# A hybrid encoder layer on eight cores: each core's 64 tokens taken as 32 from each half of the sequence

## The chip, the cores and the metric

The kernel runs on the 8 cores of one Trainium2 chip, cores 0 to 3 on one die and 4 to 7 on the other. Each core runs the same program on its own data and writes only its own rows of the output; there is no exchange between cores. The metric is the device time of the slowest core in microseconds. Engines are named as in the profile: PE (TensorE; PEld its weight loads), DVE (VectorE), ACT (ScalarE), POOL (GpSimd) and SP (SyncE, which here only issues DMAs).

## The reference

One layer of 512 tokens and width 1024, in float32. First a mixer of eight forgetting-attention heads ("fox": causal, with cumulated log forget gates) and eight differential-attention heads (chunk-causal in chunks of 64, with a relative bias), then a layer of single-neuron experts chosen by product keys, then a gate. Cut to what matters:

```python
n = rms_norm(h)
qf, kf, vf, f_logit, qd, kd, vd = split(n @ w_in)
# fox: keys up to the query's own position
logit = qf . kf * fox_scale + C[t] - C[s]          # C = cumsum(log_sigmoid(f_logit + b_f))
o_f = softmax(where(key_pos <= qpos, logit, NEG_INF)) @ vf
# diff: keys up to the end of the query's chunk of 64
smap = lambda q, k: softmax(where(chunk_causal, q . k * diff_scale + bias, NEG_INF))
o_d = rms_norm((smap(qd1, kd1) - lam * smap(qd2, kd2)) @ vd) * (1 - lambda_init)
h += concat(o_f, o_d) @ w_out
# experts: 8 heads, two key halves, top 16 of 16 x 16 sums
q = rms_norm(h) @ w_query
idx, g = top16(top16(q1 . k1) + top16(q2 . k2)), softmax of the best
h += sum over the 128 choices of a token: gelu(n . expert_in[idx]) * g * expert_out[idx]
h += sigmoid(rms_norm(h) @ w_gate) * (p @ w_ple)
```

Each of the 512 tokens chooses 128 of 16384 experts, and each expert is one row of 8 KB (in and out vectors together).

## The kernel before

Each core holds all 512 tokens (four tiles of 128, rolled so that its own 64 are the last ones) and computes keys and values of all of them, but queries, attention, experts and gate only for its own 64 tokens. These are two groups of 32 (GROUPS, GROUP). With 32 tokens in four quarters of the 128 partitions, a step treats two heads' halves at once.

**Projections.** The 16 units (UNITS) are four token tiles of fox values, four pairs of fox keys, four pairs of diff keys and four token tiles of diff values. A unit is eight chunks (wide_chunk) of three matmuls of 512 columns, since each float32 operand is split in a high and a low part (w_hi, w_lo; nT_hi, nT_lo). The weights come as 16 blocks; SP loads one into a ring of three (load_block), ACT makes its high part (high_part), POOL its low part (low_part; the first four are DVE's).

**Attention.** A score tile (tile_scores) is 128 rows of query-and-head against 512 keys. The 12 tiles of all 64 own tokens are placed among the units by a table on PE: scores, then DVE's masked maximum (score_max), ACT's exponential, DVE's diagonal of inverse sums (weight_diag), PE's turning of the weights (turn_weights), DVE's copy (weights_out) and PE's product with the values (times_values). The relative bias goes through two DRAM buffers, rel_rows and rel_skew.

**Out-projection and choice.** project_out adds to the residual h; h_ps counts the groups for which it is done. Four query steps (query_step(k), 64 matmuls each in the trace) multiply the normed tokens with a quarter of w_query (2.1 MB each); turn_query and query_scores make the scores against the sub keys, and choose(k) on DVE takes the best 16 and their indices (idx). All four query steps and choose(0) and choose(1) come ahead of the experts; choose(2) and choose(3) stand at picks 10 and 24.

**Picks.** There are 64 picks (PICKS), 32 for each group; a pick is one gather of 128 rows of 8 KB (1.049 MB), an indirect DMA that POOL issues. For each, DVE forms the dot products (expert_dot) and, after ACT's gelu, the weights (expert_spread), and PE adds the weighted rows (the matmuls counted by summed). Gather j goes into slot j % RING and waits until pick j - RING is summed. RING is 11: five slots (first_ring), four that lie over the split tokens (turned_ring) and two over query weights (query_ring), so the last six wait for all query steps (qy_ps).

**End.** When the last pick is summed, the second group's gates follow, and the output is stored. The first group's gates and the product with w_ple run in the pick loop. SP loads w_query, w_p, p_sbT and w_g (w_g_early and w_g_late, 4.2 MB together) ahead of the gathers.

Of the kernel before, what the change touches and what calls it, by code (L numbers as in the profile page):

```python
# [7 lines left out]
ALU = mybir.AluOpType  # L23
# [17 lines left out]
TILES = SEQ // P  # L41
CHUNKS = D // P
# [3 lines left out]
PAIRS = HEADS // 2  # L46
FOX_WIDTH = HEADS * HEAD
BUCKETS = 32
MAX_DIST = 128
REL_COLS = SEQ + OWN  # L50
SKEW = OWN * (REL_COLS + 1)
# [7 lines left out]
QUERY_BYTES = CHUNKS * 4 * KEY_DIM * 4  # L59
# [3 lines left out]
FIRST_RING, LATE_RING = 5, 6  # L63
RING = FIRST_RING + LATE_RING
# [6 lines left out]
UNITS = TILES + 2 * PAIRS + TILES  # L71
K_UNIT = TILES
VD_UNIT = TILES + 2 * PAIRS
BLOCKS = 16
K_BLOCK, VD_BLOCK = 4, 12
RAW_RING, SPLIT_RING = 3, 5
DVE_BLOCKS = (0, 1, 2, 3)
P_RING = 4
LOW_AT = 32


IDENT, MEAN64, MEAN32, SAME, IDENT2, IOTA = 0, 128, 256, 384, 512, 576
CONST_COLS = 592


def slot(b):

    return (b - BLOCKS) % SPLIT_RING - 1 if (b - BLOCKS) % SPLIT_RING else SPLIT_RING - 1


def units_of_block(b):

    if b < K_BLOCK:
        return TILES - 1
    return K_UNIT + b - K_BLOCK if b < VD_BLOCK else UNITS - 1


def blocks_of_unit(u):

    if u < K_UNIT:  # L100
        return range(0, K_BLOCK)
    return [u] if u < VD_UNIT else range(VD_BLOCK, BLOCKS)


def layer(nc, x, x_own, consts, own_masks, rows8, cols, mix_row, peer_rows, lambdas, b_f, bucket_hot, rel_table,
          w_blocks, w_forget, w_q, w_out, w_query, sub_keys, experts, w_gate, w_proj, p_t, out,
          rel_rows, rel_skew):
    with ExitStack() as whole:
# [3 lines left out]
        at = [(nc.sbuf_base + 31) // 32 * 32]  # L112
# [8 lines left out]
        def sb_at(name, shape, offset, end, dtype=F32):  # L121

            size = int(np.prod(shape[1:])) * 4
            assert offset + size <= end, (name, offset + size - end)
            return nc.alloc_sbuf_tensor_at(name, shape, dtype, offset=offset)
# [7 lines left out]
        ident4 = con[:, SAME:SAME + GROUP]  # L133
        h = sb("h", [P, GROUPS, QUARTER_D])
        peer_row = sb("peer_row", [P, QUARTER_D])
        col = sb("col", [P, 24])
        QF_G, KF_G, QD_G, KD_G, SUB_G = 0, 1, 2, 3, 4
        OWN_G = (8, 16)
        small = sb("small", [P, 72])
        ssq, ln_ms, rstd = small[:, 0:4], small[:, 4:8], small[:, 8:12]  # L140
        lam, c_col = small[:, 12:20], small[:, 20:24]
        top, shift0, shift = small[:, 24:36], small[:, 36:40], small[:, 40:52]
        own_ssq, own_ln, own_rstd = small[:, 52:56], small[:, 56:60], small[:, 60:64]
        eps, sign = small[:, 64:65], small[:, 65:66]
        first_ssq, first_eps = small[:, 66:67], small[:, 67:68]
        total = sb("total", [P, 12])
        inv = sb("inv", [P, 12])


        early_at = at[0]  # L150
        w_query0 = sb("w_query0", [P, CHUNKS, 2, 2 * KEY_DIM])
        early_end = at[0]
        fz = sb_at("fz", [HEADS, 6, SEQ], early_at, early_end)

        k_parts = sb_at("k_parts", [P, 2, SEQ], early_at, early_end, F32R)
        q_high = sb_at("q_high", [P, 2, PAIRS, P], early_at + 2 * SEQ * 4, early_end, F32R)
# [1550 lines left out]
```

## Time and profile before

| | us |
|---|---|
| median of 3 runs | 408.49 (406.76 to 409.09) |
| profiled execution: its span on the slowest core (core 2) | 414.8 |
| the same execution: span on core 6 | 405.3 |
| median span of cores 0 to 3, clock 0.709 | 413.5 |
| median span of cores 4 to 7, clock 0.766 | 402.3 |

Of the profiled execution the page has the span and no other time. PE is busy for 285.5 us of the 414.8 (69%), DVE 215.7 (52%), POOL 128.0 (31%), ACT 104.0 (25%); the DMA queues moved 106.06 MB, of which 67.11 by the gathers' queue. In the chain of work that ended last DMA has 39% and PE 38%. Most rows below are of core 6: a timeline's row gives the start in us from the span's start, the duration, the engine and line, what was written and read, how many instructions are grouped, and in brackets how long the engine had been idle and what ended that.

### The profile page before, as it was taken

To read this page: it belongs to the slowest core of one execution; us is meant where nothing else is said; L and a number is where in the kernel's file an instruction comes from. 1 tells how busy PE (TensorE), PEld (TensorE's weight loads), DVE (VectorE), ACT (ScalarE), POOL (GpSimd) and SP (SyncE) were. 2 spreads that over 40 slices of the span, in tenths; PEclk is the share of its full clock that TensorE was granted. 3 is DMA by queue.
4 is the path that set the end of the run, shared out by engine and by line. 5 is a ranking of instruction groups with operands and counts; after the bars stand their busy time and mean duration, and the time that the engine had idled before them with its cause. 6 is when DMAs were issued, how large, how long until landed. Compare 5 with 4: busy or idle time off the path is not lost.

```text
span 414.8 us, 5021 instructions; the slowest of 8 cores (398.4 to 414.8 us)
## 1 busy us (share of the span) xinstructions
PE 285.5 (69%) x1892; PEld 159.9 (39%) x1892; DVE 215.7 (52%) x548; ACT 104.0 (25%) x234; POOL 128.0 (31%) x102
## 2 busy tenths in 40 slices
PE   5899969499999999998984718541534343333565
PEld 2687447376667788754532101100001000000222
DVE  1872584156554444012738997449844544544542
ACT  4740304213545641012114221121102300000023
POOL 3020331846335500000450725451542432421000
PEclk9999988678877888888875555555555555555779
DMA  6969879921231237969799999999999999999960
GB/s 195 249 179 308 269 158 239 400 84 52 77 125 52 47 156 277 283 256 307 239 290 328 342 344 338 347 338 344 336 316 339 342 347 340 344 330 341 339 203 27
DMA packets 21161, 106.06 MB, mean 256 GB/s; under 512 B 3409, under 2 KB 4177, under 8 KB 12434
## 3 DMA queue, kind: packets, MB, share of 16 engines
q0 software_dynamic: 9360, 67.11, 47.9%
q1 hardware_dynamic: 11778, 38.64, 29.8%
q8 instruction: 15, 0.25, 0.2%
q14 instruction: 8, 0.07, 0.0%
HBM read 105.46 MB, written 1.46 MB: 258 GB/s over the span
## 4 chain that ended last, share of the span: by engine, by line
DMA 39%; PE 38%; issue 11%; DVE 7%; POOL 4%; ACT 1%; SPq 0%; POOLq 0%; DVEq 0%; ACTq 0%
DMA turned_ring<-in_experts,idx 21%; DMA query_ring<-in_experts,idx 17%; PE banks L746 7%; PE banks L585 4%; PE banks L589 4%; PE banks L586 4%; PE banks L579 3%; PE banks L581 2%; PE banks L580 2%; PE banks L649 2%; PE banks L902 2%; POOL w_lo L479 2%; DMA w_raw<-in_w_blocks 2%; PE banks L659 1%; POOL turned_ring L520 1%
## 5 line engine op out<-in xcount | busy, mean ns | idle before, releaser
L520 POOL DMA_INDIRECT first_ring<-in_experts,idx x30 | 33.9, 1130 | 104.1 <-DVE idx L1489 52.8
L902 PE MATMUL banks<-first_ring,spread 128*32 128x256 f32 x240 | 31.1, 610 | 45.1 <-DVE spread L1551 45.0
L1541 DVE CUSTOM_DVE_ANT_0 first_ring<-x_dup,first_ring 128x1024 f32<-128x1024 f32 x30 | 36.6, 1223 | 27.6 <-DMA first_ring<-in_experts,idx 27.6
L479 POOL TENSOR_TENSOR w_lo<-w_raw,w_hi 128x1024 fp32r<-128x1024 f32 x12 | 28.8, 2407 | 62.4 <-ACT w_hi L921 62.4
L902 PE MATMUL banks<-turned_ring,spread 128*32 128x256 f32 x192 | 24.9, 616 | 31.6 <-DVE spread L1551 31.6
L1074 ACT ACTIVATE act_z<-z 128x1 f32<-128x1 f32 x64 | 12.8, 202 | 131.4 <-DVE z L1541 131.3
L1541 DVE CUSTOM_DVE_ANT_0 turned_ring<-x_dup,turned_ring 128x1024 f32<-128x1024 f32 x24 | 29.3, 1222 | 26.6 <-DMA turned_ring<-in_experts,idx 26.6
L520 POOL DMA_INDIRECT turned_ring<-in_experts,idx x23 | 27.1, 1180 | 30.7 <-PE banks L902 21.7
L902 PEld LDWEIGHTS banks<-first_ring,spread 128*32 128x32 f32 x240 | 5.9, 137 | 68.8 <-DVE spread L1551 68.1
L579 PE MATMUL banks<-nT_hi,w_hi 128*128 128x512 f32 x64 | 30.7, 479 | 0.0
L585 PE MATMUL banks<-w_hi,nT_hi 128*128 128x512 f32 x64 | 28.5, 445 | 2.3 <-POOLq L487 2.3
L580 PE MATMUL banks<-nT_lo,w_hi 128*128 128x512 f32 x64 | 28.7, 448 | 0.0
L581 PE MATMUL banks<-nT_hi,w_lo 128*128 128x512 f32 x64 | 28.5, 446 | 0.0
L902 PE MATMUL banks<-query_ring,spread 128*32 128x256 f32 x80 | 10.8, 634 | 25.2 <-DVE spread L1551 25.2
L586 PE MATMUL banks<-w_lo,nT_hi 128*128 128x512 f32 x64 | 27.1, 423 | 0.0
L589 PE MATMUL banks<-w_hi,nT_lo 128*128 128x512 f32 x64 | 27.1, 423 | 0.0
L902 PEld LDWEIGHTS banks<-turned_ring,spread 128*32 128x32 f32 x192 | 5.2, 142 | 51.2 <-DVE spread L1551 49.9
L1551 DVE TENSOR_SCALAR spread<-con,act_z,g_all 128x32 f32<-128x32 f32 x64 | 19.0, 296 | 1.7 <-ACT act_z L1074 1.6
L1541 DVE CUSTOM_DVE_ANT_0 query_ring<-x_dup,query_ring 128x1024 f32<-128x1024 f32 x10 | 12.3, 1227 | 14.2 <-DMA query_ring<-in_experts,idx 14.2
L921 ACT CAST w_hi<-w_raw 128x1024 fp32r<-128x1024 f32 x16 | 16.3, 1038 | 6.0 <-DMA w_raw<-in_w_blocks 6.0
L520 POOL DMA_INDIRECT query_ring<-in_experts,idx x10 | 11.0, 1103 | 20.1 <-PE banks L902 19.2
L579 PEld LDWEIGHTS banks<-nT_hi,w_hi 128*128 128x128 f32 x64 | 14.4, 225 | 5.6 <-issue 2.6
(219 smaller groups left out, 512.0 us busy)
## 6 DMA issues: line engine op xcount, KB each, us to landing
w_raw<-in_w_blocks SPq DMA_DIRECT2D x16, 512.0 KB, 7.2
wq_sb<-in_w_q SPq DMA_DIRECT2D x4, 1024.0 KB, 9.3
w_o<-in_w_out SPq DMA_DIRECT2D x2, 2048.0 KB, 22.7
w_query<-in_w_query SPq DMA_DIRECT2D x2, 2048.0 KB, 7.7
w_query_late<-in_w_query SPq DMA_DIRECT2D x2, 2048.0 KB, 10.5
w_g_early<-in_w_gate SPq DMA_DIRECT2D x1, 2560.0 KB, 18.9
rel_bias<-rel_skew SPq DMA_DIRECT2D x2, 1024.0 KB
x_sb<-in_x SPq DMA_DIRECT2D x3, 512.0 KB, 8.1
```

Of the source, the lines that this page charges most:

```text
L479: nc.gpsimd.tensor_tensor(w_lo[:, s, :], w_raw[:, b % RAW_RING, :], w_hi[:, s, :].bitcast(F32), ALU.subtract).then_inc(lo_made, 1)
L520: nc.gpsimd.indirect_dma_start(out=gathered_rows(j, 0, 2 * D), out_offset=None, in_=experts, in_offset=bass.IndirectOffsetOnAxis(ap=idx[:, ...
L579: nc.tensor.matmul(own, hi, nT_hi[:, c, :], start=first, stop=False)
L580: nc.tensor.matmul(own, hi, nT_lo[:, c, :], start=False, stop=False)
L581: t = nc.tensor.matmul(own, lo, nT_hi[:, c, :], start=False, stop=last)
L585: nc.tensor.matmul(own, n_h, hi, start=first, stop=False)
L586: nc.tensor.matmul(own, n_h, lo, start=False, stop=False)
L589: t = nc.tensor.matmul(own, n_l, hi, start=False, stop=last)
L746: t = nc.tensor.matmul(banks[quarter(r), bank, at_col:at_col + width], stationary(c), weight(c, r), start=(c == first), stop=(c == last))
L902: t = nc.tensor.matmul(banks[quarter(r), Y_BANKS[j // GROUP_PICKS], 0:QUARTER_D], spread[:, j % 2, :], gathered_rows(j, D + r * QUARTER_D, ...
L1541: nc.vector.tensor_tensor_reduce(out=rows_in, in0=x_dup[j // GROUP_PICKS][:], in1=rows_in, scale=1.0, scalar=0.0, op0=ALU.mult, op1=ALU.ad ...
L1551: nc.vector.tensor_scalar(spread[:, j % 2, :], ident4, act_z[:, j:j + 1], g_all[:, j:j + 1], ALU.mult, ALU.mult).then_inc(spread_ready, 1)
```

## The change

A core now owns 32 tokens of the first half of the sequence and 32 of the second. The first 32 (group 0) see only 256 keys. Their attention is six score tiles (four pairs of diff heads, two "fours" of fox heads) placed among units 4 to 13; the units' order is diff values, diff keys, fox keys, fox values. After 14 of the 16 units (EARLY_UNITS) group 0 goes through out-projection, query_step(0) and choose(0) between chunks of the last two units; then come the six tiles of group 1 with 512 keys, in a loop of their own, and its out-projection (h_ps 2). Own tokens are normed and turned as a fifth token tile (x_mine).

The ring has 6 slots (FIRST_RING 2, then 4 of late_ring, which lie over w_o). Query steps 1, 2 and 3 stand in the pick loop at picks 3, 6 and 10 and the choices at 7, 16 and 24. w_p, p_sbT and w_g are loaded when the last values are done. rel_skew is gone.

The diff, cut to its core:

```diff
-FIRST_RING, LATE_RING = 5, 6
-RING = FIRST_RING + LATE_RING
+RING = 6
+FIRST_RING = 2
+EARLY_UNITS = VF_UNIT + TILES // 2
+GROUP_TILES = PAIRS + FOURS
+S_TILES = GROUPS * GROUP_TILES
...
+        QUERY_AT = {1: 3, 2: 6, 3: 10}
+        CHOOSE_AT = {7: 1, 16: 2, 24: 3}
...
+                sp.wait_ge(proj_done, UNITS)
+                for k in range(2, STEPS):
+                    sp.dma_start(w_query_of[k][:].rearrange("p c s n -> p (c s n)"),
+                                 w_query[k]).then_inc(wquery_in[k], 16)
+                sp.wait_ge(o_done, S_TILES)
                 sp.dma_start(w_p[:], w_proj.rearrange("(c p) n -> p c n", p=P)).then_inc(ple_in, 16)
...
-                pool.wait_ge(h_ps, 2)
                 for j in range(PICKS):
                     if j in PICKS_FROM:
                         pool.wait_ge(idx_ready, PICKS_FROM.index(j) + 1)
+                    if j == 0:
+                        pool.wait_ge(proj_done, UNITS)
+                    if j == FIRST_RING:
+                        pool.wait_ge(h_ps, GROUPS)
                     if j >= RING:
                         pool.wait_ge(summed, j - RING + 1)
-                    elif j >= FIRST_RING:
-                        pool.wait_ge(qy_ps, STEPS)
...
+                for s in range(PAIRS, GROUP_TILES):
+                    times_values(s)
+                more(last_but_one, range(0, 2))
+                project_fox(0)
+                more(last_but_one, range(2, 5))
+                turn_own(0)
+                more(last_but_one, range(5, 6))
+                own_mean(0)
+                query_step(0)
+                more(last_but_one, range(6, 8))
+                turn_query(0)
+                more(last, range(0, 1))
+                query_scores(0)
...
+                for s in range(GROUP_TILES, S_TILES + 2):
+                    if GROUP_TILES < s + 1 < S_TILES:
+                        tile_scores(s + 1)
+                    if s - 2 >= GROUP_TILES and pair_of(s - 2) is not None:
+                        times_values(s - 2)
+                    if s < S_TILES:
+                        turn_weights(s)
...
                 for j in range(PICKS):
                     since = j - GROUP_PICKS
+                    for k, at_pick in QUERY_AT.items():
+                        if j == at_pick:
+                            query_step(k)
+                        if j == at_pick + 1:
+                            turn_query(k)
+                        if j == at_pick + 2:
+                            query_scores(k)
```

POOL, its queue of gathers, before: idx holds the chosen rows, x3 means three such instructions in a row.

```order
L520 DMA first_ring<-in_experts,idx 128x2048 [waits idx_ready,h_ps]
L520 DMA first_ring<-in_experts,idx 128x2048 [waits idx_ready]
L520 DMA first_ring<-in_experts,idx 128x2048 x3
L520 DMA turned_ring<-in_experts,idx 128x2048 [waits qy_ps] x3
L520 DMA turned_ring<-in_experts,idx 128x2048 [waits qy_ps,idx_ready]
L520 DMA query_ring<-in_experts,idx 128x2048 [waits qy_ps] x2
L520 DMA first_ring<-in_experts,idx 128x2048 [waits summed] x5
```

And now:

```order
L532 DMA first_ring<-in_experts,idx 128x2048 [waits proj_done,idx_ready]
L532 DMA first_ring<-in_experts,idx 128x2048 [waits idx_ready]
L532 DMA late_ring<-in_experts,idx 128x2048 [waits h_ps]
L532 DMA late_ring<-in_experts,idx 128x2048 x3
L532 DMA first_ring<-in_experts,idx 128x2048 [waits summed] x2
L532 DMA late_ring<-in_experts,idx 128x2048 [waits summed,idx_ready]
```

Gathers 0 and 1 wait for the last unit instead of the whole out-projection, gathers 2 to 5 for the second group's out-projection, and from gather 6 on each waits for a sum.

DVE, from the end of a choice to what follows it, before (idx is its last result; L1530 and L1532 are the softmax weights, L1541 a dot product):

```order
L1456 TENSOR_TENSOR pick<-pick,i16f 128x256 [waits top_step] x2
L1460 TENSOR_REDUCE key<-pick 128x32 [waits top_step]
L1462 SCALAR_TENSOR_TENSOR idx<-key 128x16 [waits top_step]
L1530 RECIPROCAL g_inv<-g_sum 128x1 [waits soft_exp]
L1532 TENSOR_SCALAR g_all<-g_exp,g_inv 128x16 [waits g_step]
L1530 RECIPROCAL g_inv<-g_sum 128x1 [waits soft_exp]
L1532 TENSOR_SCALAR g_all<-g_exp,g_inv 128x16 [waits g_step]
L1541 ISA first_ring,z<-x_dup_111,first_ring 128x1024 [waits gathered0,dup_out]
L1541 ISA z 128x1
```

And now, after choose(0) (L1327 is a score maximum of group 1):

```order
L1469 SCALAR_TENSOR_TENSOR idx<-key 128x8 [waits top_step]
L1533 RECIPROCAL g_inv<-g_sum 128x1 [waits soft_exp]
L1535 TENSOR_SCALAR g_all<-g_exp,g_inv 128x16 [waits g_step]
L1189 COPY v_f<-banks 128x512 [waits proj_done] x2
L1327 ISA p_sb,small<-banks,rel_bias 128x512 [waits pT_done,s_done]
L1327 ISA small 128x1
L1332 TENSOR_SCALAR small<-small 128x1 [waits s_max]
```

Behind the choice stand two copies of values and group 1's first score tiles, where the next work had been the weights and the first dot product.

PE, from the last query scores into the picks, before (L809 and L822 are turn_query and query_scores, L902 a pick):

```order
L809 MATMUL banks<-con,q_own 128x128 [waits qy_T,qy_out]
L809 MATMUL banks<-con,q_own 128x128
L822 MATMUL banks<-sk,qT_own 32x128 [waits sc_out,qy_T,sk_in]
L822 MATMUL banks<-sk,qT_own 32x128 x7
L902 MATMUL banks<-first_ring,spread 32x256 [waits spread_ready]
L902 MATMUL banks<-first_ring,spread 32x256 x3
```

And now, in the pick loop, from query_scores(2) into query_step(3) (L928 is a pick, L724 the query step):

```order
L798 MATMUL banks<-sk,qT_own 32x128 [waits sc_out,h_ready,qy_T,sk_in]
L798 MATMUL banks<-sk,qT_own 32x128 x7
L928 MATMUL banks<-late_ring,spread 32x256 [waits spread_ready]
L928 MATMUL banks<-late_ring,spread 32x256 x3
L928 MATMUL banks<-late_ring,spread 32x256 [waits spread_ready]
L928 MATMUL banks<-late_ring,spread 32x256 x3
L724 MATMUL banks<-w_query_132,n2T 32x256 [waits qy_out,own_T,wquery_in3,wquery_in2]
L724 MATMUL banks<-w_query_132,n2T 32x256
L724 MATMUL banks<-w_query_133,n2T 32x256 x2
L724 MATMUL banks<-w_query_132,n2T 32x256 x2
```

The matmuls of a query step, and the wait for its weights, now stand between the matmuls of two picks.

## Rows read from the trace of the kernel before

**Rows 1.** Span and mean granted clock of two cores.

```profile
core 2: 414.8 us, clock 0.703
core 6: 405.3 us, clock 0.759
```

**Rows 2.** DMA share in tenths and GB/s, 40 slices of core 6's span.

```profile
DMA  6749979991151055999999999999999999999970
GB/s 193 207 121 264 335 118 221 286 319 69 52 193 58 9 207 164 286 345 340 294 322 345 340 343 340 342 345 343 312 336 335 344 346 340 345 342 336 311 294 28
```

**Rows 3.** Core 6: stretch, us, busy PE, PEld, DVE, ACT, POOL, PEclk, DMA share, GB/s.

```profile
300.00:360.00 60.00, 22.76 (x164) 4.82 (x164) 28.70 (x64) 8.88 (x27) 23.01 (x20) 0.50 1.00 342
100.00:120.00 20.00, 18.75 (x109) 12.80 (x110) 11.79 (x23) 9.20 (x17) 10.36 (x6) 1.00 0.28 106
```

**Rows 4.** Core 6, POOL timeline: start us, us, engine, line, operation [idle before, releaser].

```profile
301.81 0.94 POOL L520 DMA_INDIRECT query_ring<-in_experts,idx  x1 [2.28 <-PE banks L902]
...
363.17 1.95 POOL L520 DMA_INDIRECT turned_ring<-in_experts,idx  x1 [2.31 <-PE banks L902]
```

**Rows 5.** Core 6, SP timeline, first issue of the peer stage.

```profile
155.38 0.33 SPq L449 DMA_DIRECT2D w_query<-in_w_query  x1
```

**Rows 6.** Core 6, DVE timeline, the last dot product.

```profile
393.70 1.22 DVE L1541 CUSTOM_DVE_ANT_0 turned_ring<-x_dup,turned_ring 128x1024 f32<-128x1024 f32 x1
```

**Rows 7.** Core 6, PE timeline, from the forget gates to the first query step.

```profile
41.79 0.39 PE L556 MATMUL banks<-nT_hi,w_f_parts 128*128 128x512 f32 x1
...
45.51 7.09 PE L597 MATMUL banks<-wq_sb,n_own 128*64 128x512 f32 x32
...
58.60 0.38 PE L706 MATMUL banks<-con,own_c 8*128 8x8 f32 x2 [3.74 <-DVE own_c L1231]
...
60.36 0.63 PE L581 MATMUL banks<-nT_hi,w_lo 128*128 128x512 f32 x1
...
62.49 0.63 PE L580 MATMUL banks<-nT_lo,w_hi 128*128 128x512 f32 x1
...
71.11 1.02 PE L619 MATMUL banks<-kT,q_hot 128*128 128x512 f32 x2
...
84.16 0.79 PE L608 MATMUL banks<-k_hi,mean_hi 128*128 128x512 f32 x1 [9.31 <-POOL k_lo L498]
...
129.63 1.89 PE L649 MATMUL banks<-diag,p_sb 128*128 128x64 f32 x16
...
162.77 0.39 PE L585 MATMUL banks<-w_hi,nT_hi 128*128 128x512 f32 x1
...
165.95 0.39 PE L589 MATMUL banks<-w_hi,nT_lo 128*128 128x512 f32 x1
...
182.75 3.66 PE L746 MATMUL banks<-w_query,n2T 128*32 128x256 f32 x64
```

**Rows 8.** Core 6, DVE timeline, the forget scan.

```profile
53.46 3.28 DVE L1221 TENSOR_TENSOR_SCAN fz<-fz 8x512 f32<-8x512 f32 x1
```

**Rows 9.** Core 6, POOL timeline, a low part of a weight block.

```profile
80.55 2.34 POOL L479 TENSOR_TENSOR w_lo<-w_raw,w_hi 128x1024 fp32r<-128x1024 f32 x1
```

**Rows 10.** Core 6, DVE timeline, first and last operation of choose(0) and choose(1).

```profile
188.70 0.50 DVE L1483 MAX8 v<-banks 128x8 f32<-128x128 f32 x2 [4.83 <-PE banks L822]
...
198.63 0.17 DVE L1462 SCALAR_TENSOR_TENSOR idx<-key 128x8 uint32<-128x8 f32 x1
...
231.98 0.48 DVE L1483 MAX8 v<-scores 128x8 f32<-128x128 f32 x2
...
240.08 0.17 DVE L1462 SCALAR_TENSOR_TENSOR idx<-key 128x16 uint32<-128x16 f32 x1
```

**Rows 11.** Core 6, DVE timeline, score maximum and diagonal of a tile.

```profile
134.35 0.69 DVE L1314 CUSTOM_DVE_ANT_0 p_sb<-banks,rel_bias 128x512 f32<-128x512 f32 x1 [0.66 <-PE banks L632]
...
136.32 0.32 DVE L1345 TENSOR_SCALAR diag<-con,inv,small 128x64 f32<-128x64 f32 x1
```

**Rows 12.** Core 6, PE timeline, the matmuls of one pick.

```profile
219.09 1.08 PE L902 MATMUL banks<-first_ring,spread 128*32 128x256 f32 x8 [2.46 <-DVE spread L1551]
```

More of the change, by code:

```diff
@@ L41 @@
 TILES = SEQ // P
+OWN_TILE = TILES
 CHUNKS = D // P
@@ L234, in layer @@
[L234 to L242 removed]
+        p_end = at[0]
+        f_mask = sb("f_mask", [P, SEQ])
+        att_end = at[0]
+        split_at = at[0]
@@ new lines, in layer @@
+        q_tok = early.sb("q_tok", [P, 512])
+        q_sq = early.sb("q_sq", [P, 512])
+        n_own = early.sb("n_own", [P, CHUNKS, OWN])
+        q_ms = early.sb("q_ms", [P, 4, 16])
+        means = q_tok[:, 0:2 * P]
+        lam_tmp, lam_row = q_sq[:, 0:64], q_sq[:, 64:64 + 4 * HALF]
+        late = Region(fifth_at, late_nT_at)
+        w_query_of = [late.sb(f"w_query{k}", [P, CHUNKS, 2, 2 * KEY_DIM]) for k in range(2)]
+        x_dup0 = late.sb("x_dup0", [P, D])
+        late = Region(split_at, split_end)
@@ new lines, in layer @@
+        w_query_of += [late.sb(f"w_query{k}", [P, CHUNKS, 2, 2 * KEY_DIM]) for k in range(2, STEPS)]
+        late = Region(late_nT_at, nT_end)
+        first_ring = late.sb("first_ring", [P, FIRST_RING, 2 * D])
+        late = Region(wide_at, wide_end)
+        w_o = late.sb("w_o", [P, CHUNKS, D])
+        late = Region(wide_at, wide_end)
+        late_ring = late.sb("late_ring", [P, RING - FIRST_RING, 2 * D])
+        late = Region(att_at, att_end)
+        w_g = late.sb("w_g", [P, CHUNKS, D])
@@ L727, in _ @@
[L727 to L739 removed]
+                    pe.wait_ge(n_lo, 2 * TILES)
@@ new lines, in _ @@
+                after(K_UNIT + PAIRS + 2, 5, sub_means, 0)
+                for four in range(FOURS):
+                    after(K_UNIT + PAIRS + 2 * four + 3, 1, tile_scores, PAIRS + four)
+                    after(K_UNIT + PAIRS + 2 * four + 3, 6, turn_weights, PAIRS + four)
+                after(EARLY_UNITS - 1, 3, project_diff, 0)
+                pe.wait_ge(ident_in, 16)
+                turn_tokens(0)
+                for u in range(EARLY_UNITS):
+                    if u == K_UNIT:
+                        queries()
+                        forget_gates()
+                    for c in range(CHUNKS):
+                        wide_chunk(u, c)
+                        for step, args in between.get((u, c), ()):
+                            step(*args)
```

1271 lines of the change are left out of this document (635 added, 636 removed).

## The prediction

> **What bounds the kernel now.** First the span and granted clock of the cores [rows 1]: the page was taken on core 2, which was granted 0.703, while core 6, on the die with the higher clock, has a span of 405.3 us. The median of the three runs is 408.49 us, 3.2 us above that span, so I work on core 6 and add 3.2 us at the end. Then the span in 40 slices [rows 2]: from slice 16 on the DMA engines are busy to the last slice but one, and the rate stays near 340 GB/s. From 300 to 360 us they are full at 342 GB/s, with VectorE (DVE) busy for only 28.7 of the 60 us [rows 3]. The gathers say the same: 20 steps between 301.81 and 363.17 us are 3.07 us each [rows 4], for 1.049 MB. So the second half is transfers and nothing else. That stream begins with the issues that follow the one at 155.38 us [rows 5], with bytes from about 157.4, and carries the second part of w_query 2.1, w_p 1.05, w_g 4.2, w_query_late 4.2 and the gathers 67.1: 78.7 MB, 230.5 us at 0.3415 MB per us. The last dot product starts at 393.70 us [rows 6], 11.6 us before the end; I take 11.7 from the last landing. 157.4 + 230.5 + 11.7 = 399.6 against 405.3: the stream lost 5.7 us in holes.
>
> So the time is: when the stream starts, how much it then carries, its holes, and the tail. What stands before the stream is set by TensorE (PE).
>
> **The change part by part.** Three query steps and three choices go into the pick loop, the second half's attention comes behind the first choice, and the ring of gather buffers shrinks from 11 slots to 6. Only gathers 0 and 1 wait for nothing of the second group; gather 2 waits for the second group's out-projection (h_ps 2), and w_p, p_sbT and w_g (5.3 MB) wait on SP for the last value matmuls (o_done 12). The four w_query parts and gathers 0 and 1 (10.5 MB, 31 us) are through by then, so the DMA engines run dry first, and the stream proper begins at o_done 12 with 62 gathers (65.0 MB) and 5.3 MB: 70.3 MB, 205.9 us.
>
> *Up to the end of unit 13, on PE.* The first four units end where the forget gates begin, 41.79 us; the gates last to 45.51, 3.7, the queries 7.1 [rows 7]; a fifth token tile costs an estimated 0.8. 41.8 + 0.8 + 3.7 + 7.1 = 53.4. A unit is 24 matmuls of 512 columns: 14 steps between 162.77 and 165.95 give 0.227 each [rows 7], so 5.45 a unit, and 54.5 for ten. The first group's own work, by the nearest rows [rows 7]: key means, sixteen matmuls at 0.227, 3.6; query turn 0.35; four score tiles of half the 1.02 at 71.11, 2.1; their turns, a quarter of the 1.89 at 129.63 each, 1.7 to 1.9; values 1.2; sub means 0.65; the two tiles that hold four heads, with turns, 2.2; projection of the diff half, half of 3.66, 1.8: 13.6. Changing between the two kinds of work 2.0. 123.5. Two waits come with the order: values of the early units stand on DVE behind the scan of 3.28 us [rows 8], which I read as 3.1 late; and the last blocks' low parts, 2.34 us each on POOL [rows 9], queue behind each other, 3.7. 130.3. After the wait of 3.74 us at 58.60 the matmuls ran at 0.43 (five steps between 60.36 and 62.49 [rows 7]) instead of 0.227 for 3.4 us, which costs 1.6; two such spells, 3.2. **133.5 us.** Before's wait of 9.31 us at 84.16 [rows 7] I drop: it ended on low key parts, behind work that the new order has placed elsewhere.
>
> *To o_done 12.* On PE: values 2.2, the chunks of the next unit 6.1, projection 1.8, turn and mean 0.85, the query step 3.66 [rows 7], its turn, scores and handoffs 1.5: 16.1. On DVE choose(0): from 188.70 to 198.63 [rows 10] and 0.17, 10.1, less 1.0 of two operations in between that belong to the residual, 9.1. Behind it on DVE stand two softmax operations and two value copies, 1.8, and then everything of the second group. Its six score tiles of 512 keys go in lockstep between PE, DVE and ACT: scores 1.02 [rows 7], max 0.69 [rows 11] and negation 0.16, exponential with handoff 0.7, diagonal 0.32 [rows 11] with its inverse 0.5, turn 0.9 (half of 1.89): about 4 for one tile, of which the next tile's scores, issued ahead, cover 0.6 to 1. 3.4 a tile: five periods and 2.1 for the first, 19.1; then the sub-norm chain 2.6 and the last values 2.5: 24.2. One slow spell 1.6. 16.1 + 9.1 + 1.8 + 24.2 + 1.6 = 52.8: **o_done 12 at 186.3 us**. No row shows this attention by itself; as a gain the lockstep vanishes (4.8 us), as a loss all its matmuls run at half rate (5.4 a tile, 12 us). I take the value between, by the rows at 71.11 and 129.63.
>
> *The holes.* In the gather stage PE is granted 0.50 [rows 3], so a query step of 3.66 costs 7.3 there. Gather j + 6 is issued when pick j is summed. From the sum of pick 5: query_step(2) 7.3 and pick 6 1.1 on PE [rows 12]; choose(1), 8.3 us by the rows from 231.98 to 240.08 [rows 10], mostly beside it on DVE, with 4 left; picks 7 to 9 about 4; query_step(3) 7.3 and pick 10 1.1. That is 25 us to the sum of pick 10, which releases gather 16, and 3 more until its bytes flow. At the sum of pick 5 gather 8 has begun; 8 to 15 are eight gathers, 24.6 us. So a hole of 3 to 4 us. It shrinks to 2 where w_g goes ahead of the gathers, since h_ps comes after o_done 12. choose(2) and choose(3) alone are covered by five gathers in flight, 15 us. I take **3 us**, between 0 (queries at the full rate) and 14 (w_g late, each choice with a hole of 3 to 6).
>
> *The sum.* 186.3 + 2 (issue to first bytes, as 155.38 to 157.4) + 205.9 + 3 + 11.7 = 408.9 on core 6, and 3.2: **412 us**. Break-even with 408.5 is o_done 12 at 182.8.
>
> At nothing: the rel_skew copy that goes away (nothing in these rows waits for it), the order of the four kinds of units, which run at one pitch, and the parts of w_query, which now come some 20 us ahead of their use; if they came late, 6 us a part (2.1 MB) would show as a wait of PE.
>
> The stream is priced by the 342 GB/s of the row [rows 3]. The Trainium skill, *DMA: Bandwidth & Descriptors*, section Specifications, gives a limit of about 358 GB/s of HBM for a core; an estimate by that is 196 us for the 70.3 MB, and 402 for the whole. No slice here shows over 346 [rows 2].
>
> **The rivals.** *The front never waits.* If blocks and DVE's queue are in time, the waits 3.1 and 3.7, the spells 4.8, the lockstep 4.8 and the 2.0 of changes fall away: 18.4 us, **393 us**, faster. The mechanism is that PE, with units and the first group's tiles to choose between, always has one ready. For it: from 100 to 120 us PE was busy for 18.75 of 20 us at clock 1.00 [rows 3]. Against: the waits of 9.31 and 3.74 us [rows 7] show what chains over DVE and POOL do to it, and in the second group's attention there are no units left to fill in with. It decides from about 4 us.
>
> *The second attention at half rate.* There PE works for 1 to 2 us and waits; after the 3.74 us wait the pitch doubled [rows 7], and the gather stage, all short bursts, has 0.50 [rows 3]. The period grows from 3.4 to 5.4: +12, **424 us**. Against: before's single steps around 182.75 still ran at the full rate [rows 7]. The Trainium skill, *TensorE: Matmul & The Clock Gate*, section "HAM oscillation — how this bites in real kernels", says that bursts parted by waits start at the lower rate each time. The trace agrees in the gather stage, at 0.50; before's attention is mixed with units, so no row shows that stretch alone.
>
> *The ring runs dry at each choice.* If w_g does not run ahead, holes of 14 instead of 3: **423 us**. For: five gathers in flight, where before had ten. Against: the first 30 us of the stream carry w_g as well.
>
> *It does not hide what it says.* Only 2 of 64 gathers lie beside the second attention; that is in the forecast already.
>
> **How the numbers follow.** Forecast 412 (406 to 418), chance 0.52; the front never waits, 393 (387 to 401), 0.20; attention at half rate, 424 (418 to 431), 0.18; ring dry, 423 (417 to 430), 0.10. A measurement of this kernel can tell about 0.5% from no change, here 406.4 to 410.5. Of the forecast's own 0.52 some 0.10 lie below that, 0.12 within, 0.30 above. So faster 0.30, same 0.12, slower 0.58. The range leaves out half of the first rival and a third of the two upper ones: 394 to 427.
>
> **What would show it.** In the profile after: the DMA share falls between about 165 and 185 us and is full from then to the tail; the last value matmuls end at 186 ± 5 on a core with the clock of core 6; the first gather into late_ring follows them by 3 to 5 us; choose(0) ends near 160; gather 16 lands 6 to 7 us behind gather 15; the tail stays 11.7. It is wrong if o_done 12 comes before 180 (first rival) or after 193 (second), if the stream has holes of over 8 us (third), or if it carries its bytes at another rate than 342 GB/s.

## The result, and the profile after

| | us |
|---|---|
| kernel before, median of 4 runs | 408.31 (406.76 to 409.09) |
| changed kernel, median of 4 runs | 429.78 (429.4 to 430.3) |
| ratio, 95% interval | 1.0507 (1.0464 to 1.055) |

The changed kernel is 21 us slower. The forecast of 412 had the direction and missed the size; the time lies outside the range. The times below are medians of executions in which neither die ran at a lower clock; on the chip of the last four experiments the kernel before had two such, 407.99 and 406.32, so those results stand beside these two times and have no interval.

The spans of two cores of the changed kernel, which answer to [rows 1]:

```profile
core 2: 427.7 us, clock 0.740
...
core 6: 427.3 us, clock 0.736
```

Core 6 is among the slowest again, so it is compared with itself: 427.3 against 405.3 us. Its DMA share and rate in 40 slices, as in [rows 2], a slice being 10.7 us here:

```profile
DMA  7989999121066029408999956999899999999980
GB/s 207 254 245 331 262 323 328 63 98 51 0 196 198 2 97 303 192 2 229 338 332 345 333 158 239 321 327 312 323 301 316 341 348 346 342 344 340 341 321 25
```

Two things are to be seen. In slices 14 to 17, counted from 0, the engines load for a while and then stand still (2 GB/s); before, they were busy from slice 16 on. And the stretch that follows is not full: 158 and 239 GB/s in slices 23 and 24. The PE timeline of core 6 up to the last values, as in [rows 7] (start, duration, engine, line, operation, in brackets the idle time and what ended it):

```profile
127.99 1.12 PE L705 MATMUL banks<-pT,v_f 128*64 128x32 f32 x32 [0.83 <-issue]
...
138.39 5.05 PE L724 MATMUL banks<-w_query,n2T 128*32 128x256 f32 x64 [2.49 <-issue]
...
155.22 1.02 PE L656 MATMUL banks<-k_d,q_d 128*128 128x512 f32 x2
...
159.86 1.94 PE L681 MATMUL banks<-diag,p_sb 128*128 128x64 f32 x8 [3.62 <-DVE diag L1347]
...
161.59 2.02 PE L656 MATMUL banks<-k_d,q_d 128*128 128x512 f32 x2
...
165.10 1.94 PE L681 MATMUL banks<-diag,p_sb 128*128 128x64 f32 x8 [1.49 <-DVE diag L1347]
...
187.49 3.63 PE L705 MATMUL banks<-pT,v_f 128*64 128x32 f32 x64 [1.28 <-DVE oT L1366]
```

127.99 is where the first group's last values begin, right behind unit 13. 138.39 is query_step(0). From 159.86 on the first tiles of the second group take 5.25 us each (159.86 to 165.10), the fox tiles behind them 6.07 (170.35 to 176.42), and their matmuls take twice as long as the one at 155.22. The last values end at 191.1. The same core in three stretches of the stream (columns as in [rows 3]: us, busy PE, PEld, DVE, ACT, POOL, then PEclk, DMA share, GB/s):

```profile
192.00:240.00 48.00, 21.49 (x268) 9.46 (x260) 16.19 (x49) 6.70 (x19) 11.10 (x11) 0.71 0.96 311
240.00:290.00 50.00, 26.32 (x226) 9.09 (x226) 33.83 (x101) 9.57 (x28) 14.16 (x14) 0.57 0.80 271
290.00:390.00 100.00, 35.07 (x256) 7.03 (x252) 53.88 (x138) 14.07 (x42) 34.97 (x32) 0.50 0.98 331
```

And the last dot product, which answers to [rows 6]:

```profile
415.69 1.22 DVE L1544 CUSTOM_DVE_ANT_0 late_ring<-x_dup,late_ring 128x1024 f32<-128x1024 f32 x1
```

From there to the end are 11.6 us, as before. So from 191.1 to 415.7 the stream took 224.6 us for its 70.3 MB; at 0.3415 MB per us they are 205.9. The other 18.7 us are lost, about 10 of them between 240 and 290 us (50 x (1 - 271/341.5)), 5 ahead of 240 and 3.5 between 290 and 330, where the rate is 312 GB/s.

**Where the 429.8 come from**, beside the forecast's 412: last values at 191.1 instead of 186.3, +4.8; start and holes of the stream 18.7 instead of 5, +13.7; around the span 2.5 instead of 3.2, -0.7. Together 429.8.

### The profile page after: what moved, and what is told of

Its sections match the earlier page's. It is cut to its first block, busy times and chain, and to the rows that moved or that the text cites. A ratio compares the mean times of both kernels' runs of the same rounds, so it can differ in the third digit from the quotient of the medians.

```text
span 427.7 us, 5152 instructions; the slowest of 8 cores (419.7 to 427.7 us)
## 1 busy us (share of the span) xinstructions
PE 274.7 (64%) x1952; PEld 156.2 (37%) x1952; DVE 200.4 (47%) x531; ACT 102.4 (24%) x235; POOL 120.9 (28%) x102
## 4 chain that ended last, share of the span: by engine, by line
PE 42%; DMA 31%; DVE 15%; issue 8%; ACT 3%; POOL 1%; SPq 0%; DVEq 0%; POOLq 0%
DMA late_ring<-in_experts,idx 18%; DMA first_ring<-in_experts,idx 9%; PE banks L724 7%; PE banks L928 4%; PE banks L582 3%; PE banks L584 3%; PE banks L583 3%; PE banks L589 3%; PE banks L593 2%; PE banks L590 2%; DMA x_sb<-in_x 2%; PE banks L681 2%; PE banks L705 2%; PE banks L602 2%; DMA w_raw<-in_w_blocks 2%
## 5 line engine op out<-in xcount | busy, mean ns | idle before, releaser
L928 PE MATMUL banks<-late_ring,spread 128*32 128x256 f32 x336 | 42.3, 593 | 70.7 <-DVE spread L1554 70.6
L532 POOL DMA_INDIRECT late_ring<-in_experts,idx x41 | 44.9, 1096 | 118.9 <-PE banks L928 79.3
L1544 DVE CUSTOM_DVE_ANT_0 late_ring<-x_dup,late_ring 128x1024 f32<-128x1024 f32 x42 | 51.4, 1224 | 54.5 <-DMA late_ring<-in_experts,idx 54.5
L928 PE MATMUL banks<-first_ring,spread 128*32 128x256 f32 x176 | 22.5, 601 | 54.2 <-DVE spread L1554 54.1
L928 PEld LDWEIGHTS banks<-late_ring,spread 128*32 128x32 f32 x336 | 8.3, 135 | 102.4 <-DVE spread L1554 100.9
L1104 ACT ACTIVATE act_z<-z 128x1 f32<-128x1 f32 x64 | 12.5, 202 | 124.7 <-DVE z L1544 124.7
L589 PE MATMUL banks<-w_hi,nT 128*128 128x512 f32 x64 | 28.1, 440 | 5.7 <-POOL w_lo L494 3.2
L928 PEld LDWEIGHTS banks<-first_ring,spread 128*32 128x32 f32 x176 | 4.3, 136 | 69.3 <-DVE spread L1554 68.6
L1554 DVE TENSOR_SCALAR spread<-con,act_z,g_all 128x32 f32<-128x32 f32 x64 | 19.0, 297 | 19.1 <-ACT act_z L1104 19.1
L582 PE MATMUL banks<-nT,w_hi 128*128 128x512 f32 x64 | 26.9, 421 | 0.0
L590 PE MATMUL banks<-w_lo,nT 128*128 128x512 f32 x64 | 26.1, 407 | 0.0
L593 PE MATMUL banks<-w_hi,nT 128*128 128x512 f32 x64 | 26.0, 406 | 0.0
L584 PE MATMUL banks<-nT,w_lo 128*128 128x512 f32 x64 | 25.1, 392 | 0.0
L583 PE MATMUL banks<-nT,w_hi 128*128 128x512 f32 x64 | 25.0, 390 | 0.0
L724 PE MATMUL banks<-w_query,n2T 128*32 128x256 f32 x256 | 20.4, 488 | 2.5 <-issue 2.5
L512 POOL TENSOR_TENSOR k_lo<-k_sq,k_hi 128x512 fp32r<-128x512 f32 x8 | 11.0, 1375 | 26.8 <-ACT k_hi L1013 26.8
L589 PEld LDWEIGHTS banks<-w_hi,nT 128*128 128x128 f32 x64 | 12.5, 196 | 11.4 <-POOL w_lo L494 4.0
```

Of the source, the lines that this page charges most:

```text
L532: nc.gpsimd.indirect_dma_start(out=gathered_rows(j, 0, 2 * D), out_offset=None, in_=experts, in_offset=bass.IndirectOffsetOnAxis(ap=idx[:, ...
L582: nc.tensor.matmul(in_halves(own), hi, n_h, start=first, stop=False)
L583: nc.tensor.matmul(in_halves(own), hi, n_l, start=False, stop=False)
L584: t = nc.tensor.matmul(in_halves(own), lo, n_h, start=False, stop=last)
L589: nc.tensor.matmul(own, n_h, hi, start=first, stop=False)
L590: nc.tensor.matmul(own, n_h, lo, start=False, stop=False)
```

## The experiments

Theory S: in the pick loop query step and choice stall the picks in series, and a ring of six is emptied by it. Theory C: the second group's attention is long because PE runs it at half its clock. The experiments ran on other chips than the result: beside them the kernel before took 410.9 us (e1 to e4) and 410.6 (e5 to e8) instead of 408.3. So the differences in us for e1 to e8 are ratios to the kernel before on the same chip, times 408.3; the changed kernel is +20.7 by that. It was not run again on those chips, and each ratio is known to about 2 us either way.

**e1, the gelu ahead of the copies (ACT).**

```diff
-                    for k, at_pick in QUERY_AT.items():
-                        if j == at_pick:
-                            query_out(k)
...
                     activate(j)
+                    for k, at_pick in QUERY_AT.items():
+                        if j == at_pick:
+                            query_out(k)
...
```

> The changed kernel with one change on ACT: in each pick the gelu (activate) comes ahead of the copies of the query step (query_out, query_turned_out, scores_out) instead of behind them. Theory S (the stalls stand in series: ACT waits for the query step before it gives the gelu, so the spread, and behind it the choice on DVE, start only when the query step is over): the holes of the stream shrink by about 8 us, 429.8 becomes 422. Rival R (six slots are too few for gathers of this length, whatever stands in the loop): 429 to 430.

Measured: 423.93, ratio 1.0325 (1.0272 to 1.0378), 7.4 us less than the changed kernel. What it removes is seen on ACT, in the changed kernel on core 6:

```profile
235.73 0.47 ACT L1078 ACTIVATE q_own<-banks,small 128x256 f32<-128x256 f32 x1 [8.91 <-PE banks L724]
236.11 0.19 ACT L1104 ACTIVATE act_z<-z 128x1 f32<-128x1 f32 x1
...
258.87 0.47 ACT L1078 ACTIVATE q_own<-banks,small 128x256 f32<-128x256 f32 x1 [8.65 <-PE banks L724]
259.24 0.19 ACT L1104 ACTIVATE act_z<-z 128x1 f32<-128x1 f32 x1
```

The copy of query_step(2) (L1078) waits 8.91 us for PE, and the gelu of pick 6 (L1104) stands behind it. On PE the steps are

```profile
230.66 4.99 PE L724 MATMUL banks<-w_query,n2T 128*32 128x256 f32 x64
...
253.05 5.74 PE L724 MATMUL banks<-w_query,n2T 128*32 128x256 f32 x64
```

and on DVE the spread of pick 6 (L1554), then the choice from its first to its last operation, then the spread of pick 10:

```profile
236.33 0.30 DVE L1554 TENSOR_SCALAR spread<-con,act_z,g_all 128x32 f32<-128x32 f32 x1 [2.57 <-ACT act_z L1104]
...
236.54 0.48 DVE L1490 MAX8 v<-scores 128x8 f32<-128x128 f32 x2
...
244.65 0.18 DVE L1469 SCALAR_TENSOR_TENSOR idx<-key 128x16 uint32<-128x16 f32 x1
...
259.47 0.30 DVE L1554 TENSOR_SCALAR spread<-con,act_z,g_all 128x32 f32<-128x32 f32 x1 [6.19 <-ACT act_z L1104]
```

So choose(1) starts at 236.5, after the query step (230.66 + 4.99), and ends at 244.8: 5.0 and 8.3 us one behind the other. In e1 the spread no longer waits for ACT, and the choice starts as soon as the dot product of pick 7 and this spread are done:

```profile
234.54 0.30 DVE L1554 TENSOR_SCALAR spread<-con,act_z,g_all 128x32 f32<-128x32 f32 x1
...
234.75 0.48 DVE L1490 MAX8 v<-scores 128x8 f32<-128x128 f32 x2
```

```profile
240.00:290.00 50.00, 25.11 (x234) 8.66 (x234) 33.99 (x99) 9.93 (x29) 18.37 (x16) 0.61 0.92 310
```

The stretch from 240 to 290 us has 310 GB/s instead of 271. Theory S holds; rival R (the ring alone) said 429.

**e2, no steps in the loop.** All 64 picks use the choices of step 0.

```diff
-        QUERY_AT = {1: 3, 2: 6, 3: 10}
-        CHOOSE_AT = {7: 1, 16: 2, 24: 3}
+        QUERY_AT = {}
+        CHOOSE_AT = {}
...
-                                                     in_offset=bass.IndirectOffsetOnAxis(ap=idx[:, j:j + 1], axis=0)
+                                                     in_offset=bass.IndirectOffsetOnAxis(ap=idx[:, j % TOPK:j % TOPK + 1], axis=0)
```

> The changed kernel without query steps 1 to 3 and choices 1 to 3 (work left out: all picks use the 16 choices of step 0). Ring of 6 as it is. Theory S: with nothing in the loop that stalls it the gathers follow each other at 3.07 us, at least 9 us less, 421 or below. Rival R: the holes stay, 428 or more.

Measured: 421.06, ratio 1.0266 (1.0213 to 1.032), 9.8 us less. On core 2:

```profile
192.00:240.00 48.00, 13.35 (x134) 4.07 (x132) 14.54 (x33) 4.09 (x14) 11.39 (x12) 0.57 0.94 303
240.00:290.00 50.00, 21.96 (x136) 5.21 (x136) 23.21 (x49) 4.22 (x18) 16.83 (x17) 0.50 0.99 337
290.00:390.00 100.00, 35.72 (x260) 7.23 (x260) 47.13 (x100) 11.32 (x39) 34.91 (x32) 0.50 0.99 336
```

With a ring of six and nothing in the loop the stream runs at 337 GB/s: six slots are enough for gathers alone. What stays low is the start, 303 GB/s from 192 to 240: 146 from 190 to 200 and 294 from 200 to 210, while w_g and the first gathers are under way together. Why the second ten are low is not shown.

**e3, fill matmuls in the second attention.**

```diff
+                def fill(bank, n):
+                    for _ in range(n):
+                        nc.tensor.matmul(banks[:, bank, 0:512], ident, k_d[:, 0, 0:512], start=True, stop=True,
+                                         skip_group_check=True)
+
                 for s in range(GROUP_TILES, S_TILES + 2):
                     if GROUP_TILES < s + 1 < S_TILES:
                         tile_scores(s + 1)
+                    if s == GROUP_TILES:
+                        fill(PT_BANKS[1], 4)
+                    elif s < S_TILES:
...
+                        fill(PROJ_BANK, 1)
```

> The changed kernel with fill matmuls (128x512, results not used) in PE's waits of the second group's attention: four ahead of the first turn, one ahead of each later one, two ahead of the last values. Theory C (the attention takes 33.7 us because its matmuls run at half rate): the matmuls of a tile take 1.0 and 0.97 us instead of 2.02 and 1.94, a tile 3.4 to 4 us instead of 5.25 to 6.1, and the last values end about 10 us earlier: 420. Rival H (the handoffs between PE, DVE and ACT set the period): at most 2 us less, or up to 4 us more since the fills take PE's time: 428 to 434.

Measured: 421.55, ratio 1.0258 (1.0198 to 1.0318), 10.2 us less. The fills (first row), two turns and the last values on core 3:

```profile
156.47 3.60 PE L874 MATMUL banks<-k_d,con 128*128 128x512 f32 x8
...
160.28 1.08 PE L681 MATMUL banks<-diag,p_sb 128*128 128x64 f32 x8 [0.22 <-DVE diag L1359]
...
163.76 1.08 PE L681 MATMUL banks<-diag,p_sb 128*128 128x64 f32 x8 [0.64 <-DVE diag L1359]
...
180.15 2.06 PE L705 MATMUL banks<-pT,v_f 128*64 128x32 f32 x64
```

Here 156 to 186 us, first of the changed kernel on core 6, then of e3 on core 3:

```profile
156.00:186.00 30.00, 22.83 (x121) 15.20 (x120) 11.46 (x40) 5.16 (x13) 2.05 (x2) 0.54 0.63 211
```

```profile
156.00:186.00 30.00, 28.87 (x272) 16.07 (x270) 13.05 (x45) 5.84 (x15) 2.05 (x2) 1.00 0.65 222
```

PEclk 1.00 (2.4 GHz) instead of 0.54, a turn 1.08 instead of 1.94, a tile 3.5 instead of 5.25 (a fox tile 4.1 instead of 6.07), the last values done at 182.2 instead of 191.1, although PE does more work. Theory C holds; the handoffs alone allow the short period.

**e4, the kernel before with six slots.**

```diff
-FIRST_RING, LATE_RING = 5, 6
+FIRST_RING, LATE_RING = 5, 1
```

> The kernel before with a ring of 6 slots instead of 11 (LATE_RING 1), nothing else changed; query steps and two of the choices stay ahead of its picks. Theory S: a choice alone (8.3 us) is covered by five gathers in flight (15 us), 408 to 411. Rival R: holes as in the changed kernel, 416 or more.

Measured: 426.67, ratio 1.0385 (1.0325 to 1.0444), 15.7 us slower than the kernel before. Rival R named this outcome, but not where it comes from. On core 1:

```profile
207.38 0.94 POOL L520 DMA_INDIRECT query_ring<-in_experts,idx  x1 [7.21 <-PE banks L746]
223.12 1.85 POOL L520 DMA_INDIRECT first_ring<-in_experts,idx  x1 [14.80 <-PE banks L902]
```

```profile
214.00:220.00 6.00, 3.25 (x36) 1.59 (x34) 5.58 (x21) 2.30 (x8) 0.00 (x0) 0.50 0.20 82
220.00:226.00 6.00, 3.44 (x28) 0.80 (x32) 5.76 (x13) 2.04 (x6) 2.61 (x2) 0.50 0.01 1
```

Gather 5 is issued at 207.4 and gather 6 only at 223.1, when pick 0 is summed; in between the stream runs dry (1 GB/s). In the kernel before, gathers 5 to 10 all go out from 204.42 on, ahead of the first pick. So most of what the eleven slots are worth, some 11 of the 15.7 us (5 GB/s from 216 to 222, 34 from 222 to 228), lies ahead of the picks, as work for the DMA engines while the query steps and choices run, and neither theory had said so. The rest stands behind the two choices in the loop: they end at 254.8 and 301.4, and the rate falls to 221 GB/s from 258 to 264 and to 274 from 306 to 312. So five gathers in flight did not quite cover a choice alone, against theory S; without steps in the loop six slots suffice (e2).

**e5, the edits of e1 and e3 together.**

```diff
+                    fill(PT_BANKS[1], 4)
...
                     activate(j)
+                    for k, at_pick in QUERY_AT.items():
+                        if j == at_pick:
+                            query_out(k)
```

> The edits of e1 (gelu ahead of the copies) and e3 (fill matmuls) together. If the holes and the half-rate attention are two separate losses, their gains add: 7.4 + 10.2 us of the 20.7 that the change costs, so a ratio to the kernel before of 1.008 (between 1.004 and 1.013). If an earlier start only meets the same stalls sooner and the gains overlap: 1.02 or more.

Measured: 414.9, ratio 1.0104 (1.0046 to 1.0162), 16.5 us less than the changed kernel; 7.4 + 10.2 are 17.6. Within the intervals they add: two separate losses.

**e6, choose(0) cut in three around the first tile.**

```diff
-                choose(0)
-                expert_weights(0)
+                parts = choose(0)
+                next(parts)
+                score_max(GROUP_TILES)
+                next(parts)
+                weight_diag(GROUP_TILES)
+                for _ in parts:
+                    pass
```

> The changed kernel with choose(0) cut in three on DVE: its first part, then the score maximum of the second group's first tile, then its second part, that tile's diagonal, then the rest; ACT's softmax of the choice follows the tile's exponential. Theory Q (the second group's attention waits on DVE behind the whole choice, 3.6 us of PE idle before its first turn): 3 to 5 us less, ratio 1.039 to 1.043. Rival (the period of the tiles sets the end, a start of the first one alone brings nothing): 1.048 or more.

Measured: 428.38, ratio 1.0444 (1.0386 to 1.0503), 2.6 us less, with intervals that overlap the changed kernel's. The trace tells more (PE, core 6: the first two turns and the last values):

```profile
158.14 1.00 PE L681 MATMUL banks<-diag,p_sb 128*128 128x64 f32 x8
...
163.43 1.94 PE L681 MATMUL banks<-diag,p_sb 128*128 128x64 f32 x8 [3.37 <-DVE diag L1348]
...
185.82 3.58 PE L705 MATMUL banks<-pT,v_f 128*64 128x32 f32 x64 [1.27 <-DVE oT L1367]
```

The first turn waits for nothing now, and the second waits 3.37 us for its diagonal, behind the rest of the choice. Most of the wait has moved by a tile.

**e7, e1, e3 and e6 together, with half-size fills.**

```diff
-                        nc.tensor.matmul(banks[:, bank, 0:512], ident, k_d[:, 0, 0:512], start=True, stop=True,
+                        nc.tensor.matmul(banks[:, bank, 0:256], ident, k_d[:, 0, 0:256], start=True, stop=True,
...
-                        fill(PT_BANKS[1], 4)
+                        fill(PT_BANKS[1], 2)
```

> The edits of e1, e3 and e6 together, with half-size fills (256 columns, two ahead of the first turn). If the three losses add: 7.4 + 10 + 4 and 1 to 3 less for shorter fills, ratio 0.992 to 1.002, no slower than the kernel before. If the shorter fills let the clock fall: 1.01 or more.

Measured: 415.6, ratio 1.0114 (1.0066 to 1.0163): nothing gained over e5. The turn of the fourth tile, first on core 0 (span 399.3), then on core 6 (414.4):

```profile
165.68 1.08 PE L681 MATMUL banks<-diag,p_sb 128*128 128x64 f32 x8 [0.29 <-DVE diag L1360]
```

```profile
174.51 1.97 PE L681 MATMUL banks<-diag,p_sb 128*128 128x64 f32 x8
```

With the shorter fills core 0 had 2.4 GHz at this turn and core 6 had fallen to 1.2, in the same execution (PEclk 1.00 from 165 to 167 us on core 0, 0.50 from 174 to 177 on core 6). That this is what kept e7 from gaining is not shown: cores 3 and 5 had 1.00 from 156 to 172 us, and their spans are 408.5 and 411.1, outside the 399 to 405 that the expectation of e9 gives for such cores.

**e8, w_p, p_sbT and w_g behind pick 25.**

```diff
                 sp.wait_ge(o_done, S_TILES)
+                sp.wait_ge(summed, 26)
                 sp.dma_start(w_p[:], w_proj.rearrange("(c p) n -> p c n", p=P)).then_inc(ple_in, 16)
```

> The changed kernel with w_p, p_sbT and w_g loaded only after pick 25 is summed instead of after the last values. Same bytes. Theory S: they lie in front of the gathers while the picks stand still in query steps and choices, so they fill what would be holes; put behind, 6 to 10 us are added, ratio 1.065 to 1.075. Rival B (the stream carries the same bytes in either order): 1.046 to 1.055.

Measured: 436.74, ratio 1.0626 (1.0575 to 1.0677), 4.9 us slower than the changed kernel: the sign that theory S gives, a little under its 6 us. Two stretches on core 3, the first around the end of choose(1) at 235.5:

```profile
234.00:240.00 6.00, 1.94 (x24) 0.99 (x24) 3.90 (x9) 1.10 (x2) 0.94 (x1) 0.50 0.09 30
252.00:258.00 6.00, 3.17 (x41) 1.05 (x41) 4.16 (x10) 0.77 (x4) 2.76 (x3) 0.73 0.68 195
```

Without w_g in front the hole behind choose(1) opens earlier and is deeper, 30 GB/s from 234 to 240 instead of 97 from 246 to 252 on core 6 of the changed kernel. So the forecast's cover by w_g was real.

**e9, e1, e3 and e6 with full fills, and two chunks moved ahead of query_step(0).**

```diff
                 own_mean(0)
-                query_step(0)
                 more(last_but_one, range(6, 8))
-                turn_query(0)
+                query_step(0)
                 more(last, range(0, 1))
+                turn_query(0)
+                more(last, range(1, 2))
                 query_scores(0)
...
+                        fill(PROJ_BANK, 2 if s == GROUP_TILES + 1 else 1)
```

> The edits of e1, e3 and e6 together with full fills (512 columns, two ahead of the first turn and two ahead of the second, one ahead of each later one, two ahead of the last values), and two chunks of the last units moved ahead of query_step(0). Theory: in e7 the short fills lost the clock on some cores (1.2 GHz from the third tile on) and kept it on others, whose spans were 399 to 405 us; with full fills all cores keep it, ratio 0.985 to 0.998, faster than the kernel before. If the gains overlap, as the sums e5 and e7 leave open: 1.005 to 1.012.

Measured: 411.5, against 407.99 and 406.32: not faster, and by the ratio to them, 1.01, no better than e5 and e7. So the lost clock was not all that held e7 back. All eight cores have PEclk 1.00 from 156 to 176 us, and the last values end at 178.4 on core 5, 12.7 us earlier than on core 6 of the changed kernel. But from there to the end of its span, 409.5, are 231.1 us, of which 70.3 MB and the tail explain 217.5; 13.6 are still lost, some in the same stretch:

```profile
240.00:290.00 50.00, 18.98 (x128) 4.38 (x124) 36.98 (x121) 9.98 (x26) 16.49 (x16) 0.54 0.96 317
```

**e10, a ring of five.**

```diff
-RING = 6
+RING = 5
```

> The changed kernel with a ring of 5 slots instead of 6 (RING 5). Theory S: each stall in the loop eats the slots in flight, so a slot fewer makes each of the two or three holes 3 us longer: 6 to 8 us more, ratio 1.065 to 1.071. If six slots have slack once the picks run: 1.047 to 1.054.

Measured: 436.97 (435.05 to 439.57), 7 us over the changed kernel's 429.78 on another chip, 9 by the ratio to the kernel before's two times on this one: about what theory S had, and not the 1.047 to 1.054 of slots with slack. From 240 to 290 us, core 0, where the changed kernel has 271 GB/s:

```profile
240.00:290.00 50.00, 22.03 (x212) 8.18 (x212) 33.96 (x114) 10.92 (x29) 11.23 (x12) 0.65 0.63 224
```

**e11, e9 with choices 1 to 3 spread over five picks each.**

```diff
                     if j in CHOOSE_AT:
-                        for _ in choose(CHOOSE_AT[j]):
-                            pass
-                    if j - 2 in CHOOSE_AT:
-                        expert_weights(CHOOSE_AT[j - 2])
+                        parts = choose(CHOOSE_AT[j])
+                    if any(j - n in CHOOSE_AT for n in range(5)):
+                        next(parts, None)
+                    if j - 6 in CHOOSE_AT:
+                        expert_weights(CHOOSE_AT[j - 6])
```

> The edits of e9, and choices 1 to 3 cut in five parts of 1.2 to 2.9 us that stand behind the dot products of five picks in a row, from picks 6, 16 and 24 on. In e9 the stream takes 179.5 us from pick 8 to the last, against 173.6 for as many gathers in e2, where no step stands in the loop. Theory S: the 5.9 us between them are the choices as blocks, so 3 to 6 us less than e9, 406 to 408, ratio to the kernel before 0.992 to 1.000. If these holes have another cause: as e9, 411 to 412.

Measured: 405.91 (405.73 to 406.55), 5.6 us less than e9. On core 4:

```profile
184.00:240.00 56.00, 25.95 (x320) 11.70 (x320) 26.41 (x75) 9.37 (x25) 15.09 (x15) 0.70 0.98 331
240.00:290.00 50.00, 21.91 (x160) 5.79 (x160) 38.49 (x124) 10.60 (x31) 17.71 (x17) 0.54 1.00 333
290.00:390.00 100.00, 38.99 (x328) 9.59 (x332) 49.64 (x109) 12.34 (x42) 34.99 (x32) 0.55 0.99 340
```

333 GB/s in the middle stretch. This is 24 us under the changed kernel and no more than 2 us under the kernel before (406.32 and 407.99): level with it, not shown to be faster.

**e12, the changed kernel with the spread choices alone.**

```diff
-        CHOOSE_AT = {7: 1, 16: 2, 24: 3}
+        CHOOSE_AT = {6: 1, 16: 2, 24: 3}
...
+                    if any(j - n in CHOOSE_AT for n in range(5)):
+                        next(parts, None)
```

> The changed kernel with choices 1 to 3 cut in five parts as in e11, and nothing else; ACT still waits for each query step before the gelu. Theory S (query step and choice stand in series, so taking away either as a block helps nearly as much as e1): 5 to 8 us less, ratio 1.031 to 1.039. If only the query steps make the holes: 1 to 3 us less, 1.043 or more.

Measured: 421.48 (420.18 to 422.94), 8 us under 429.78 on another chip, 6 by the ratio to the two times on this one: what theory S gives. The first choice also starts a pick earlier here, at pick 6. On core 3:

```profile
240.00:290.00 50.00, 27.15 (x238) 9.11 (x234) 35.92 (x110) 11.29 (x31) 19.77 (x17) 0.61 0.93 316
```

To take away either block, the wait for the query step on ACT (e1) or the choice as one piece on DVE (e12), helps almost as much as to take away both (e2). That fits theory S: they cost because they stand one behind the other.

## Why the prediction was wrong in size, point by point

- *The stream is the end.* Right. From the last dot product to the end are 11.6 us, 330 to 390 us runs full (344 GB/s), 70.3 MB lie behind the last values, and the DMA engines stand still ahead of it.
- *Up to unit 13, 133.5.* Too late by some 6: unit 13's end is just ahead of 127.99. The wait of 3.7 for the last blocks' low parts came, as 1.59 us at 113.35 and 1.57 at 116.57. The wait of 3.1 and the two slow spells did not: from 20 to 127 us PE has one other wait of over 1 us (1.58 at 72.87), and PEclk is 1.00 from 20 to 128 us.
- *To the end of choose(0), 158.7 by the sum.* It ended at 156.0. But query_step(0) waited 2.49 us and then took 5.05 instead of 3.66, on core 6. I had put the parts of w_query 20 us ahead of their use; the second one is issued only when unit 13 is done, at 127.19, and its last bytes came near 138, so this was one of the edits costed at nothing that had its price here.
- *"3.4 a tile: five periods and 2.1 for the first."* **The first step that failed.** It took the matmuls of the second attention at the full rate, "by the rows at 71.11 and 129.63"; these stood among units, and this stretch has none. Measured 5.25 us a tile and 6.07 for a fox tile; from the end of choose(0) to the last values it took 35.1 us instead of 27.6, and e3 gives 10.2 us back. It was the second rival (424, chance 0.18), and its argument, the pitch after a 3.74 us wait, was the better one. Its sign, last values after 193, did not show only because choose(0) ended 2.7 us earlier than forecast. The Trainium skill, *TensorE: Matmul & The Clock Gate*, section "HAM oscillation — how this bites in real kernels", describes bursts of matmuls parted by waits for a DMA, each of which starts at the lower rate. The trace agrees for bursts parted by waits for DVE: a granted clock of 0.54 in this stretch, and 1.00 with fills.
- *"choose(1), 8.3 us ..., mostly beside it on DVE, with 4 left", holes of 3 us.* **The second step that failed**, and by the sum above the larger. I followed PE and DVE and not ACT: its copy of the query step stands ahead of the gelu, so spread and choice wait for the step's end. The holes were about 10 us from 240 to 290 alone, and e2 gives 9.8 back. The 8.3 us themselves hold, though the rows at 231.98 and 240.08 are of choose(2), which stands at pick 10 of the kernel before; choose(1) ran from 207.57 to 215.68 and took as long. "choose(2) and choose(3) alone are covered by five gathers" was too kind as well: choose(3) stands at 296.7 to 305.0 us on core 6 of the changed kernel, and from 290 to 330 us the rate is 312 GB/s, where e2 has 337; e11 gains 5.6 us over e9 by spreading the choices.
- *2 us from issue to first bytes.* Undersized: from 192 to 198 us the rate was 186 GB/s, and the stretch to 240 has 311 (303 in e2, where no step stands in the loop). From 191.1 to 240 some 5 us were lost instead of 2.
- *w_g in front covers holes.* Right in sign: 4.9 us (e8).
- *The rivals as alternatives.* The half-rate attention (+12) and the dry ring (+11) were given as two cases of 424 and 423 that exclude each other. They have separate causes and both came: 412 + 12 + 11 would have been 435, and e5 shows that their prices add. The range, built from single cases, ended at 427.
- *The front never waits, 393.* The front did gain (127 instead of 133.5), but the attention took it back.

## What to carry to other kernels

When a step is moved into a loop, follow its results on every in-order engine, the copying one too: what stands behind that copy in program order waits for the whole step, and a ring has to cover the sum of steps in series. A stretch that loses its dense neighbour work on PE, as the second attention did here (0.54), is better costed at the lower clock until a trace shows it at the full one. And rivals with separate causes can all come true, so a range has to hold their sum.

## What was not expected of the hardware

Matmuls without use made the kernel 10 us faster: PEclk 1.00 instead of 0.54 in that stretch, although PE was busy for 28.87 of 30 us instead of 22.83. With half-size fills two cores of one execution went apart in their clock, with spans of 399.3 and 414.4; the clock is not all of that, since cores 2 and 5, both at 1.00 from 156 to 172 us, have 401.8 and 411.1.

The same load came at different times on different cores. query_step(0) on core 0 of the changed kernel, where core 6 waited 2.49 us and ran 5.05:

```profile
137.16 3.66 PE L724 MATMUL banks<-w_query,n2T 128*32 128x256 f32 x64 [0.20 <-issue]
```

The cores that wait here are the slowest ones. In the changed kernel the step waited 1.8 to 2.5 us on cores 1, 2, 5 and 6, whose spans are 425.2 to 427.7 us, and at most 1.3 on the other four, 419.7 to 421.9. In e3 it was cores 0, 3, 4 and 7 that waited 1.4 to 2.2 us (416.8 to 420.4), and the others at most 0.2 (409.8 to 412.0). On core 6 choose(0) ends 2.6 us later than on core 0, and the last values 4.1 later. So a load that the forecast put at nothing goes with some 5 to 8 us of the slowest core's time; no run issued it earlier, so that it is the cause is not shown. Nor was it tried which of their neighbours' loads makes the difference.
